# Summing every fourth expert row of the first token tile on VectorE instead of TensorE

### What does this kernel compute?

```python
def peer(h, w_q, sub_keys, u, v):
    ...
    best_s, best_pos = lax.top_k(cand_s, PEER_TOPK)
    expert_idx = jnp.take_along_axis(cand_i, best_pos, axis=-1)
    gate = jax.nn.softmax(best_s, axis=-1).astype(h.dtype)
    def block(args):
        xb, idxb, gb = args
        ub = jnp.take(u, idxb, axis=0)
        act = jax.nn.gelu(jnp.einsum('td,thkd->thk', xb, ub), approximate=False)
        vb = jnp.take(v, idxb, axis=0)
        return jnp.einsum('thk,thkd->td', gb * act, vb)
```

### What was edited?

Slots 0, 4, 8, ..., 124 of tile 0 are summed by VectorE, as every second slot of tile 1 is already: 32 more slots. `products` on TensorE and the diagonals on ScalarE are left out for them. The ring keeps its six places. The first sum of tile 1, which overwrites `acc`, now waits until tile 0's total has been read out of it, and the drain of tile 0 adds `acc` to `wide` where it copied `wide` alone.

```diff
-ON_DVE = frozenset(range(128, 256, 2))
+ON_DVE = frozenset(range(0, 128, 4)) | frozenset(range(128, 256, 2))
...
                 v_row = rows_at[spot(g)][:, D:2 * D]
                 if n_dve(g) == n_dve(g // SLOTS * SLOTS):
+                    if g >= SLOTS:
+                        dve.wait_ge(drained, g // SLOTS)
                     ve.tensor_scalar(acc[:, :], v_row, wgts[:, c:c + 1], None, ALU.mult).then_inc(summed, 1)
                 else:
                     dve.wait_ge(summed, n - 1)
```

### Where does the old version spend its time?

The page is one execution under the profiler, slowest core; times in us unless marked ns, Lnnn a source line. Parts: engine busy times, 40 slices in busy tenths (PEclk is TensorE's granted clock), DMA queues, the critical chain, the costliest instruction groups (busy, mean ns, idle before and its releaser), DMA issues.

```text
span 1993.6 us, 18486 instructions
## 1 busy us (share of the span) xinstructions
PE 1696.8 (85%) x5520; PEld 1022.7 (51%) x5520; DVE 1176.5 (59%) x3005; ACT 788.1 (40%) x2016; POOL 576.2 (29%) x516
## 2 busy tenths in 40 slices
PE   7999989899888898976689998768998779777776
PEld 5558878787554354434357765435553333222222
DVE  2003643211777788876766666667878997544444
ACT  2113234201344444444655553334444545333333
POOL 0000000000333343432344333343444345433331
PEclk8999999999899999988899999889999889999999
DMA  5322222243899999997999999999999999999997
GB/s 198 130 85 85 79 91 96 74 185 140 324 383 387 376 399 405 418 351 290 409 376 419 419 419 420 391 397 388 420 405 372 400 390 413 420 421 421 420 421 298
DMA packets 92948, 644.57 MB, mean 323 GB/s; under 512 B 10288, under 2 KB 11440, under 8 KB 16944
## 3 DMA queue, kind: packets, MB, share of 16 engines
q0 software_dynamic: 73728, 536.90, 66.5%
q1 hardware_dynamic: 18544, 104.39, 13.6%
q10 hardware_dynamic: 576, 2.10, 0.3%
HBM read 641.26 MB, written 2.10 MB: 323 GB/s over the span
## 4 chain that ended last, share of the span: by engine, by line
PE 47%; DMA 22%; DVE 20%; ACT 6%; issue 4%; POOL 0%; DVEq 0%; ACTq 0%; SPq 0%; POOLq 0%
PE bank L543 28%; DMA arena<-in_uv,arena 21%; PE wide L552 15%; DVE arena L1016 5%; DVE arena L1217 3%; DVE arena L1214 2%; DVE arena L1236 1%; ACT diag L786 1%; PE wide L651 1%; DVE ys L1221 1%; DVE hT L1016 1%; PE bank L565 1%; DVE arena L1259 1%; DVE arena L1261 1%; PE bank L667 1%
## 5 line engine op out<-in xcount | busy, mean ns | idle before, releaser
L552 PE MATMUL wide<-arena,diag 128*128 128x512 f32 x1376 | 690.0, 643 | 196.6 <-ACT diag L786 196.3
L520 POOL DMA_INDIRECT arena<-in_uv,arena x408 | 459.9, 1127 | 1212.5 <-DVE arena L1262 521.1
L1016 DVE CUSTOM_DVE_ANT_0 arena<-arena 128x1024 f32<-128x1024 f32 x408 | 488.3, 1221 | 200.1 <-DMA arena<-in_uv,arena 198.6
L552 PEld LDWEIGHTS wide<-arena,diag 128*128 128x128 f32 x1376 | 265.6, 203 | 562.7 <-ACT diag L786 317.0
L543 PE MATMUL bank<-hT,W 128*128 128x256 f32 (+2 forms) x1600 | 407.6, 411 | 6.9 <-ACT ys L890 4.5
L543 PEld LDWEIGHTS bank<-hT,W 128*128 128x128 f32 x1600 | 309.4, 194 | 111.8 <-issue 75.7
L783 ACT ACTIVATE acts<-acts 128x1 f32<-128x1 f32 x448 | 89.4, 200 | 492.4 <-DVE acts L1016 492.3
L786 ACT ACTIVATE diag<-diag,acts 128x128 f32<-128x128 f32 x448 | 180.0, 402 | 42.5 <-ACT acts L783 1.5
L777 ACT ACTIVATE diag<-cst,arena 128x128 f32<-128x128 f32 x448 | 173.2, 387 | 0.1
L552 PE MATMUL wide<-hT,diag 128*128 128x512 f32 x208 | 102.8, 630 | 27.2 <-ACT diag L786 27.2
L543 PE MATMUL bank<-mx,W 128*128 128x256 f32 x512 | 115.2, 379 | 0.7 <-ACT mx L949 0.7
(11 more groups left out here) (171 smaller groups left out, 1606.8 us busy)
## 6 DMA issues: line engine op xcount, KB each, us to landing
W<-in_w_in SPq DMA_DIRECT2D x52, 1024.0 KB, 5.0
W<-in_w_pq SPq DMA_DIRECT2D x16, 1024.0 KB, 7.6
W<-in_w_br SPq DMA_DIRECT2D x24, 512.0 KB, 7.1
W<-in_w_out SPq DMA_DIRECT2D x8, 1024.0 KB, 9.4
arena<-in_uv,arena POOLq DMA_INDIRECT x408, 10.7
W<-in_w_kv SPq DMA_DIRECT2D x4, 1024.0 KB, 13.3
hT<-in_xT SPq DMA_DIRECT2D x4, 512.0 KB, 9.4
arena<-in_x SPq DMA_DIRECT2D x4, 512.0 KB, 9.4
```

The source lines that it names most:

```text
L520: pool.indirect_dma_start(rows_at[spot(g)], None, a["uv"], bass.IndirectOffsetOnAxis(ap=idx[:, t, k:k + 1], axis=0))\
L552: last = mm(wide[:, 512 * c:512 * c + 512], diag[:, s, :], rows_at[s][:, D + 512 * c:D + 512 * c + 512], start=False, stop=False, skip_gro ...
L1016: ve.tensor_tensor_reduce(rows_at[s][:, 0:D], rows_at[s][:, 0:D], h2[:, t, :], 1.0, 0.0, ALU.mult, ALU.add, acts[:, 0, s:s + 1]).then_inc( ...
```

### How fast was the old version?

| what | value |
|---|---|
| median of 3 runs | 1997.15 us (1996.01 to 1998.33) |
| the profiled execution's own time | 1995.41 us |
| its span in the trace | 1993.6 us |
| TensorE (PE) busy | 1696.8 us, 85% |
| VectorE (DVE) busy | 1176.5 us, 59% |
| ScalarE (ACT) busy | 788.1 us, 40% |
| GpSimd (POOL) busy | 576.2 us, 29% |
| mean DMA rate | 323 GB/s |
| granted TensorE clock, mean | 0.95 |

### Faster or slower?

The edit cost 0.70% of the run time.

| | before | changed |
|---|---|---|
| median | 1996.58 us | 2010.49 us |
| ratio of the changed kernel to before | | 1.0070, 95% interval 1.0052 to 1.0088 |
| span of the profiled execution | 1993.6 us | 2006.1 us |

The kernel became slower by 13.9 us, or 0.70%. The stretches of the profiled executions, cut at the drains (the instruction that reads `wide` out at a tile's end), show where. The first of them answers to the first of the earlier trace rows. Columns: start and end, length, busy time of each engine with its instructions, granted TensorE clock, DMA share, GB/s.

What follows compares the result with a forecast made beforehand. Tile 0's stretch was held bound by TensorE freeing ring places, DMA and VectorE; VectorE's 301 + 41 + 20 and the transfers put floors near 362 us against 382. Half that gain, 10 us, gave 1987 us, range 1970 to 2005.

Steps and rivals of the forecast that it cites:

- the value of freeing TensorE: Tile 0's stretch: TensorE, freeing ring places, is one of three close limits; taking 32 of 128 slots off it shortens the stretch.
- 82 us of matmuls: TensorE in tile 0: 32 slots of four records at 638 ns, 2.55 us a slot, leave its work.
- its floors: Tile 0's stretch: VectorE's work at 362 us and the transfers at 361 us, both about 20 us under today's 382.
- the 250 forecast: TensorE in tile 0's stretch: 331.57 us busy before, 250 us needed once 82 us of work goes.
- the 10 us above VectorE's floor of 362 us: Tile 0's stretch: bursts and landings let only half of the 20 us gain count, giving 372 us.
- The terms of the floor: VectorE in tile 0: 301 us of present work, 41 us of sums and 20 us of weight waits, 362 us.
- A third step: DMA: Transfers in tile 0's stretch: the same bytes at 409 GB/s instead of 387 take 361 us.
- The other side: Tile 0: sums in VectorE's order delay dots and top-k; 28 us landing waits, VectorE 390 us, kernel 2005 us; slower: 0.30.

### Why was the prediction wrong?

**The main cause.** The 32 sums put 41 us of work and 21 us of new waits into VectorE's fixed order in tile 0's stretch, and the relief of TensorE paid for only a part of that. With the sums cut to an eighth of their columns (28.9 us less on VectorE), and the order, the waits for weights and TensorE's lighter work kept, the kernel fell from 0.70% above the one before to 0.11% (0.9998 to 1.0025), and the stretch from 396.6 to 385.3 us, the length before the change. A short sum also gives its place of the ring back sooner, so this alone does not tell VectorE's time from the held place. Operations of the sums' size that wait for no weight and hold no place do: added to the kernel before, 41 us of them cost 0.45% (9 us; 7 us by the medians), and added to a kernel with TensorE relieved, 11.6 us. So neither engine set the pace alone: of 41 us put on VectorE 7 to 12 us showed, and of 24 us taken off TensorE 6.

**The sum by parts**, each from a run against the kernel before. Cutting TensorE's columns in the 32 slots to an eighth, with VectorE untouched: 0.30% faster, 6 us. Adding 32 operations of the sums' size on VectorE to that: from 0.9970 to 1.0028, 11.6 us slower. What the change has beyond these two: from 1.0028 to 1.0070, some 8 us, a difference whose own uncertainty, from the two intervals, is about 5 us. The three add up to the 14 us measured because the last is what remains. It holds the sum's wait for its weight and the place of the ring held until the sum is done, less what the rest of the relief gave: the kernel with cut columns still made 32 diagonals, and its TensorE was busy 24 us less than before the change, not 42.

**A step that failed: the value of freeing TensorE.** The prediction took 82 us of matmuls off an engine that was 87% busy and for which GpSimd waited 231.3 us, and counted on a stretch 10 us shorter net, up to 20 us by its floors. The 82 us count records that overlap: the 128 records left out held a quarter of 250.0 us busy, 62.5 us. The 384 that remained then took 19 us more than their three quarters, at 683 ns instead of 638 and a granted clock of 0.89 instead of 0.94. TensorE's busy time fell by 42 us, to 290.5 and not to the 250 forecast, and its waits for diagonals rose from 52.4 to 106.1 us. With 24 us of relief and nothing added on VectorE, the stretch shortened by 7.7 us (385.6 to 377.9) and the kernel by 6. In that run GpSimd still waited 224.6 us for TensorE. Such a wait names the engine that came last before a place came free: by the order of the work TensorE waits for a diagonal, which waits for gelu, which waits for VectorE's dot. Whether VectorE or the transfers (DMA share 0.98 in that run, against 0.97) kept the relief from paying more, no run separates.

**The term that was off most: the 10 us above VectorE's floor of 362 us.** The prediction let VectorE's new work take the place of its idle time and left 10 us for landing waits and everything else. The terms of the floor were right: the sums 41 us (1281 ns each), the weight waits 20 us (20.7), together with its other work 358.3 us. But 38.3 us stood above them, not 10. The stretch of 396.6 us is 337.6 us busy, 20.7 us of weight waits, 23.0 us of landing waits, and 15.3 us of other gaps, which the prediction left out though the kernel before had them too (385.6 - 301.6 - 62.0 = 22.0 us). Nor do landing waits vanish as VectorE fills up: with 41 us of operations added that hold no place, 36.1 us of 62.0 stayed. In the changed kernel the same stream that would pick up landed rows also frees places. Here is one such place, from the timeline of all engines (start and duration in us; in brackets the idle time before and what ended it):

```profile
685.58 0.08 DVE L1016 DVE_READ_ACCUMULATOR2_ANT acts<- 128x1 f32 x1
685.58 0.48 DVE L1216 MAX8 arena<-ys 128x8 f32<-128x128 f32 x2
...
691.48 0.21 DVE L1219 FIND_INDEX8 arena<-arena 128x8 uint32<-128x53 f32 x1
691.61 1.20 DVE L1016 CUSTOM_DVE_ANT_0 arena<-arena 128x1024 f32<-128x1024 f32 x1
692.74 1.22 DVE L1016 CUSTOM_DVE_ANT_0 arena<-arena 128x1024 f32<-128x1024 f32 x1
692.91 0.20 ACT L794 ACTIVATE acts<-acts 128x1 f32<-128x1 f32 x1 [6.52 <-DVE acts L1016]
693.88 1.28 DVE L1033 SCALAR_TENSOR_TENSOR acc<-arena,wgts,acc 128x1024 f32<-128x1024 f32 x1
...
695.08 1.22 DVE L1016 CUSTOM_DVE_ANT_0 arena<-arena 128x1024 f32<-128x1024 f32 x1
695.44 1.68 POOL L520 DMA_INDIRECT arena<-in_uv,arena  x1 [5.22 <-DVE acc L1033]
```

From 685.6 to 691.6 us VectorE does top-k work. ScalarE stands 6.52 us for the next dot, and the dot of the slot to be summed, the next slot's dot and the sum must all pass before GpSimd, idle for 5.22 us, can gather into the place. In a slot of TensorE the place hangs on the slot's own dot and the products; in a slot of VectorE it hangs on two dots and a sum.

**A third step: DMA.** The prediction let the transfers run at 409 GB/s. They fell from 387 to 375 GB/s. With TensorE alone relieved they reached 393. The bytes are the same in all these kernels, so the lower rate goes with the longer stretch and does not explain it. The prediction's 361 us for the transfers lie 36 us under the changed kernel's stretch.

**The other side was named rightly, and sized short.** The prediction's strongest way to a slower kernel was that each sum stands in VectorE's order and holds up later dots, with VectorE at 390 us and the kernel at 2005. VectorE needed 396.6 us and the kernel 2010.5: landing waits were 23.0 us where that case had 28, and its busy time and weight waits 358.3 where it had 362, but the 15.3 us of other gaps had no term. This case had been given a chance of 0.30, and the range ended at 2005.

**What stays open.** How the last 8 us split between the weight wait and the held place, and how much more they would be without the rest of the relief. Issuing each sum one dot later cut the weight waits from 20.7 to 1.0 us and raised GpSimd's waits for sums from 73.5 to 169.1 us; the kernel then stood at 1.0082, no better. The held place was not taken away by itself in any run.

The weight waits themselves can be read from the trace. Nine of the 12, 7.4 us of the 20.7, are 0.79 or 0.85 us each and stand behind a table load on ScalarE: after a top-k step's exponential, the gelu needs its table again. One case from the changed kernel's timeline:

```profile
680.23 1.28 ACT L794 ACT_TABLE_LOAD   x1 [3.15 <-DVE acts L1016]
681.53 0.20 ACT L794 ACTIVATE acts<-acts 128x1 f32<-128x1 f32 x1
681.76 0.29 ACT L799 ACTIVATE wgts<-acts,arena 128x1 f32<-128x1 f32 x1
682.09 1.28 DVE L1033 SCALAR_TENSOR_TENSOR acc<-arena,wgts,acc 128x1024 f32<-128x1024 f32 x1 [0.79 <-ACT wgts L799]
```

The load itself stood until the dot was done: before the ten loads of these slots ScalarE was idle 28.8 us in all. In the kernel before, the 17 loads of this stretch in front of such a gelu started with 0.3 us of idle time in all, and in most cases the gelu still had to wait for its dot afterwards, so the load lay in time that ScalarE would have waited anyway. One of them:

```profile
697.04 1.28 ACT L783 ACT_TABLE_LOAD   x1
...
699.87 0.20 ACT L783 ACTIVATE acts<-acts 128x1 f32<-128x1 f32 x1 [1.55 <-DVE acts L1016]
```

The Trainium skill, "ScalarE: Activation LUTs", section "What ACT_TABLE_LOAD costs", puts the load itself at about 1283 ns; the trace agrees, with 1283 ns for the mean of the 10 loads at this line in the stretch.

The other three weight waits make 13.4 us. There ScalarE, in its own fixed order, first stood for TensorE's products for the top-k scores, and VectorE stood behind it:

```profile
540.81 0.39 ACT L956 ACTIVATE qpT<-bank 128x256 f32<-128x256 f32 x1 [3.03 <-PE bank L543]
544.69 0.83 ACT L962 ACTIVATE ys<-bank 128x256 f32<-128x256 f32 x2 [3.49 <-PE bank L733]
545.42 0.20 ACT L794 ACTIVATE acts<-acts 128x1 f32<-128x1 f32 x1
545.64 0.29 ACT L799 ACTIVATE wgts<-acts,arena 128x1 f32<-128x1 f32 x1
...
545.97 1.29 DVE L1033 SCALAR_TENSOR_TENSOR acc<-arena,wgts,acc 128x1024 f32<-128x1024 f32 x1 [6.36 <-ACT wgts L799]
```

What either kind is worth in the kernel's time, no run shows.

### What carries over to other kernels?

Who is named last before a buffer comes free is not yet what sets the pace: follow the wait one engine further, and if that engine's own idle time ends with work of another, relieving it can pay little (6 us here for 24 us less of its busy time). Where records of an engine overlap, take what a change removes as a share of their busy time, not as count times mean (62.5 us here, not 82). Before moving work onto an engine that works in one fixed order and feeds all others, add up its stretch fully: busy time, each kind of wait and the small gaps; waits for transfers are only partly free room, since 41 us put there cost 7 to 9 us although 62 us of such waits stood open. And when the engine that consumes a buffer changes, count what must pass in that engine's order before the buffer is free again, bursts of other work included.

### What did the runs show of the hardware?

The relieved TensorE became slower for each matmul: over tile 0's stretch its mean went from 638 ns at a granted clock of 0.94 to 683 ns at 0.89, while its share of busy time fell from 86% (332.9 of 385.6 us) to 73% (290.5 of 396.6 us). With an eighth of the columns in 32 slots and no work added anywhere, the clock was 0.90. Over the whole run of the changed kernel the shortest of these matmuls took 592 ns and the longest 1222, so the mean mixes stretches at the full clock, 2.4 GHz, with others at the lower level, 1.2 GHz. The work taken off in scattered pieces gave back 43.3 us, where its share of the former busy time was 62.5 us.

GpSimd's issue of a gather took 0.94 us in most cases and up to 1.99 us in others; of those released by a sum in tile 0's stretch, the mean was 1.29 us, against 1.13 us for those released by TensorE before (1.20 us in the changed kernel). The gather at 695.44 us above, of 1.68 us, begins while the dot at 695.08 reads two operands from SBUF. The Trainium skill, "SBUF — State Buffer", section "SBUF: two separate sides", says that VectorE and GpSimd share a pair of ports by an exclusive lock. The trace is in keeping with that, but no run here separates it from other causes. More such work on VectorE is not enough for longer issues: with 32 operations of the sums' size and two operands in SBUF added to the kernel before, the mean was 1.11 us, against 1.12 before.
